# Other distances in SBUF between the split weights and the activations of a float32 decoder layer

### What is the reference?

```python
def reference(x, norm_g, w_in, b_in, ..., w_branch, w_out, w_ff1, w_ff2):
    for l in range(DEPTH):
        h = rms_norm(x, norm_g[l, 0])
        p = h @ w_in[l] + b_in[l]
        (a_u, a_v, b_q, b_k, b_v, b_z, b_beta, b_dec, c_q, c_k, c_v, gates) = split_columns(p)
        a_u = jax.nn.gelu(a_u, approximate=False)
        a_v = layer_norm(jax.nn.gelu(a_v, approximate=False), sgu_ln_g[l], sgu_ln_b[l])
        y_a = chunked_spatial_gating(a_u, a_v, w_spatial[l], b_spatial[l])
...
        o = gated_delta_rule(dq, dk_, dv_, beta, g).astype(x.dtype)
        o = rms_norm(o, dn_norm_g[l]) * jax.nn.silu(b_z.reshape(bsz, s, DN_HEADS, DN_HEAD_DIM))
        y_b = o.reshape(bsz, s, BRANCH_WIDTH)
...
        y_c = stick_breaking_attention(...)
        branches = jnp.stack([y_a, y_b, y_c], axis=0)
        proj = jnp.einsum('nbsw,nwd->bsnd', branches, w_branch[l])
        gate = jax.nn.sigmoid(gates.reshape(bsz, s, N_BRANCHES, D_MODEL))
        mixed = jnp.sum(gate * proj, axis=2) @ w_out[l]
        x = x + rms_norm(mixed, norm_g[l, 1])
        h = rms_norm(x, norm_g[l, 2])
        f = jnp.square(jax.nn.relu(h @ w_ff1[l])) @ w_ff2[l]
        x = x + rms_norm(f, norm_g[l, 3])
    return x
```

### What was edited?

Only declarations change. The four tiles of split weights stand in the order w_hi0, w_lo0, w_hi1, w_lo1 in place of w_hi0, w_hi1, w_lo0, w_lo1, with unused tiles of 64, 96, 128 and 64 bytes in a partition behind them, and bd_sub (128 bytes) stands ahead of w_raw in place of behind bd_egc. No instruction is added, removed or moved.

```diff
         up_incl, up_strict, lo_incl = consts[:, C_UPI, :], consts[:, C_UPS, :], consts[:, C_LOI, :]
+        bd_sub = sb("bd_sub", [P, 4, NCH])
         w_raw = [sb(f"w_raw{s}", [P, KT * P]) for s in range(2)]
-        w_hi = [sb(f"w_hi{s}", [P, KT, P], f32r) for s in range(2)]
-        w_lo = [sb(f"w_lo{s}", [P, KT, P], f32r) for s in range(2)]
+        w_hi, w_lo = [], []
+        for s, (hi_gap, lo_gap) in enumerate(((16, 24), (32, 16))):
+            w_hi.append(sb(f"w_hi{s}", [P, KT, P], f32r))
+            sb(f"gap_hi{s}", [P, hi_gap])
+            w_lo.append(sb(f"w_lo{s}", [P, KT, P], f32r))
+            sb(f"gap_lo{s}", [P, lo_gap])
         act_hi = sb("act_hi", [P, KT, S], f32r)
         act_lo = sb("act_lo", [P, KT, S], f32r)
         bd_g = sb("bd_g", [P, 4, NCH])
         bd_beta = sb("bd_beta", [P, 4, NCH])
         bd_gc = sb("bd_gc", [P, 4, NCH])
         bd_egc = sb("bd_egc", [P, 4, NCH])
-        bd_sub = sb("bd_sub", [P, 4, NCH])
```

### Where does the old version spend its time?

One profiled execution on the slowest core, in us unless ns is written; L12 is line 12 of the kernel. 1 busy time (PEld: TensorE's weight loads), 2 busy tenths in 40 slices (PEclk: granted clock), 3 DMA queues, 4 the chain that ended last, 5 costly groups with the idle time before them and its releaser, 6 DMA issues.

```text
span 1863.7 us, 24534 instructions
## 1 busy us (share of the span) xinstructions
PE 1836.7 (99%) x9100; PEld 1470.9 (79%) x9100; DVE 1137.2 (61%) x1711; ACT 845.8 (45%) x1408; POOL 40.0 (2%) x63
## 2 busy tenths in 40 slices
PE   9999999999999999999999999999999999999998
PEld 7887777777787878788787778888788878877786
DVE  6724565676646555532545554787787776656767
ACT  6315555554453443533343334556443445424452
POOL 0000000000101010100000000000000000000000
PEclk9999999999999999999999999999999999999999
DMA  5232131322322232132534444553456577777867
GB/s 193 90 124 104 51 108 52 114 86 79 136 102 91 83 110 83 54 113 83 189 124 155 142 144 136 181 182 123 153 184 211 198 244 250 248 251 240 261 206 253
DMA packets 113349, 276.41 MB, mean 148 GB/s; under 512 B 12432, under 2 KB 12496, under 8 KB 113232
## 3 DMA queue, kind: packets, MB, share of 16 engines
q1 hardware_dynamic: 110928, 270.66, 42.6%
q10 hardware_dynamic: 2304, 4.20, 0.6%
HBM read 196.14 MB, written 78.68 MB: 147 GB/s over the span
## 4 chain that ended last, share of the span: by engine, by line
PE 87%; DVE 6%; DMA 4%; issue 1%; ACT 1%; SPq 0%; DVEq 0%; ACTq 0%
PE gemm L385 11%; PE gemm L387 11%; PE gemm L386 11%; PE gemm L793 3%; PE gemm L794 3%; PE gemm L795 3%; DMA w_raw<-w_stream 2%; PE z L1985 2%; PE z L1745 2%; PE z L1989 2%; PE z L1988 2%; PE gemm L1942 2%; PE gemm L1944 2%; PE gemm L1943 2%; PE dn L1767 2%
## 5 line engine op out<-in xcount | busy, mean ns | idle before, releaser
L385 PE MATMUL gemm<-act_hi,w_hi 128*128 128x512 f32 x832 | 351.4, 422 | 0.5 <-issue 0.5
L387 PE MATMUL gemm<-act_hi,w_lo 128*128 128x512 f32 x832 | 327.8, 394 | 0.0
L386 PE MATMUL gemm<-act_lo,w_hi 128*128 128x512 f32 x832 | 326.7, 393 | 0.0
L363 DVE TENSOR_TENSOR w_lo<-w_raw,w_hi 128x1024 fp32r<-128x1024 f32 x114 | 139.6, 1224 | 178.5 <-ACT w_hi L359 153.2
L431 ACT ACTIVATE stage<-gemm,cols 128x512 f32<-128x512 f32 x104 | 71.5, 688 | 259.6 <-PE gemm L387 255.9
L387 PEld LDWEIGHTS gemm<-act_hi,w_lo 128*128 128x128 f32 x832 | 157.2, 189 | 35.2
L385 PEld LDWEIGHTS gemm<-act_hi,w_hi 128*128 128x128 f32 x832 | 158.1, 190 | 31.9 <-issue 6.7
L386 PEld LDWEIGHTS gemm<-act_lo,w_hi 128*128 128x128 f32 x832 | 158.3, 190 | 29.0 <-issue 3.3
L359 ACT ACTIVATE w_hi<-w_raw 128x1024 fp32r<-128x1024 f32 x102 | 107.3, 1052 | 32.3 <-PE gemm L795 15.5
L2181 DVE TENSOR_TENSOR_SCAN a_P<-a_keep,a_P,a_floor 128x512 f32<-128x512 f32 (+3 forms) x96 | 94.0, 1007 | 37.6 <-ACT a_keep L1251 37.3
L793 PE MATMUL gemm<-act_hi,w_hi 128*128 128x512 f32 x256 | 101.0, 395 | 0.5 <-DVE w_lo L363 0.4
(11 more groups left out here) (486 smaller groups left out, 4099.3 us busy)
## 6 DMA issues: line engine op xcount, KB each, us to landing
w_raw<-w_stream SPq DMA_DIRECT2D x142, 512.0 KB, 4.3
projections<-stage SPq DMA_DIRECT2D x60, 512.0 KB, 2.9
w_raw<-w_stream SPq DMA_DIRECT2D x112, 256.0 KB, 4.3
hidden_quarters<-mixed SPq DMA_DIRECT2D x92, 256.0 KB, 3.9
sum_x<-hidden_quarters SPq DMA_DIRECT2D x50, 256.0 KB, 4.0
gate<-projections SPq DMA_DIRECT2D x48, 256.0 KB, 2.7
f_t<-hidden_quarters SPq DMA_DIRECT2D x44, 256.0 KB, 4.7
d_in<-projections SPq DMA_DIRECT2D x12, 512.0 KB, 5.9
```

The source lines that it names most:

```text
L363: nc.vector.tensor_tensor(w_lo[s][:], w_raw[s][:].rearrange("p (k c) -> p k c", k=KT), w_hi[s][:].bitcast(f32), ALU.subtract).then_inc(lo_ ...
L385: nc.tensor.matmul(g_bank[hf][:], w_hi[s][:, k, :], a_hi[:, k, t], start=(k == 0), stop=False)
L386: nc.tensor.matmul(g_bank[hf][:], w_hi[s][:, k, :], a_lo[:, k, t], start=False, stop=False)
L387: last = nc.tensor.matmul(g_bank[hf][:], w_lo[s][:, k, :], a_hi[:, k, t], start=False, stop=(k == KT - 1))
```

### How fast was the old version?

| | before |
|---|---|
| time, median of 3 runs | 1861.64 us (1860.62 to 1865.35) |
| the profiled execution: its own time, span | 1865.45 us, 1863.7 us |
| TensorE matmul busy | 1836.7 us (99%), 9100 matmuls |
| TensorE weight load busy | 1470.9 us (79%) |
| VectorE, ScalarE, GpSimd busy | 1137.2 (61%), 845.8 (45%), 40.0 us (2%) |
| mean granted TensorE clock | 0.996 |
| chain that ended last | PE 87%, DVE 6%, DMA 4%, issue 1%, ACT 1% |

### Did it help?

Slower: a run takes 0.58% more time than it did.

| | before | after |
|---|---|---|
| time, median of 4 runs | 1862.56 us (1860.62 to 1865.35) | 1873.99 us (1871.02 to 1875.55) |
| ratio of the times | | 1.0058, 95% interval 1.0038 to 1.0078 |
| profiled execution, span | 1863.7 us | 1873.8 us |
| TensorE matmul busy | 1836.7 us | 1849.2 us |
| VectorE, ScalarE, GpSimd busy | 1137.2, 845.8, 40.0 us | 1138.3, 846.0, 39.9 us |

What follows compares the result with a forecast made beforehand. The prediction took TensorE to bound the kernel, number of matmuls times start pitch. From 1861.6 us it took 12 us for pre, y and q products reaching the faster pitch, giving 1850 us, range 1838 to 1882.

Steps and rivals of the forecast that it cites:

- The kernel's time goes by TensorE's pitch alone: Whole kernel: TensorE busy 1836.7 of 1863.7 us, so time is number of matmuls times start pitch; nothing else moves.
- The two pitches come from the tiles' places and not from what VectorE does beside them: 128x512 products: 227 ns on act, 232 on ya, laid to byte distances from weights; were VectorE the cause, nothing changes.
- bd_sub in front brings every tile into the fast class, 11 to 13 us: Products of pre, y and q, some 2200, join act_hi's class and lose 5 to 6 ns each: 11 to 13 us.
- The new distances are harmless: Weight tiles 352, 288, 192 and 64 bytes from activations: assumed to cost nothing, 128 bytes being the bad distance.
- The strongest way to the other side: Only aligned distance fast; gaps cost roughly 3800 act_hi and act_lo products 6 ns each: 23 us, 1884 us; slower overall 0.31.

### Why was the prediction wrong?

The prediction was 1850 us in a range of 1838 to 1882, with slower at 0.31; measured were 1873.99 us, on the other side of before. The range was wide enough to hold both signs, so that it holds the measured time says nothing for the mechanism.

**The main cause.** The four gaps put the split weights 352, 288, 192 and 64 bytes (beyond whole kilobytes) from the activations. Before, that distance was a multiple of 256 bytes for the 3834 products counted in the trace whose moving tile is act_hi or act_lo, and they followed each other at 228.2 ns; after, at 231.9 ns: 14.0 us. With the gaps and the new order of the weight tiles alone the kernel took 1877.15 us; with bd_sub alone in front 1849.76 us; with bd_sub in front, a single gap of 256 bytes and the new order 1851.79 us, so the size of the gaps and not the order does it.

**"The kernel's time goes by TensorE's pitch alone": right.** Its busy time rose by 12.5 us while VectorE's and ScalarE's stayed within 1.1 us and the clock at 0.996. The distances from start to start alone give 10.7 us, and the spans differ by 10.1 us.

**"The two pitches come from the tiles' places and not from what VectorE does beside them": right.** 227 and 232 ns were read as two classes of distance, zero and 128 bytes. Shifting all activations by 128 bytes against the weights moved the groups looked at from 389 to 395 ns mean duration; shifting weights and activations together by 32 bytes left 227 ns. VectorE was busy 1137 to 1138 us in the three kernels (bd_sub in front alone, with the 128 bytes, with the 32 bytes), and its work was the same, so it does not make the difference.

**"bd_sub in front brings every tile into the fast class, 11 to 13 us": right in itself.** Alone it brought 12.4 us (1862.17 to 1849.76 us). The count behind it came near by luck: 2200 products of pre, y and q against the weights were estimated, 384 of pre, 576 of y and about 1250 of q. The program has 288, 720 and 720 of them, 1728 in all, and 384 more in the slow class that were not counted: 288 of act against the weight tiles s_hi and s_lo, and 96 of pre whose weights lie in the act tiles.

**"The new distances are harmless": the step that failed.** The trace before held only two distances, 0 and 128 bytes modulo 256, and the prediction took the one known to be slow as the exception. It was the fast one that is special. A common gap of 64 bytes cost 10 us over the aligned layout measured beside it (1861.73 against 1851.79 us), one of 128 bytes 28 us (1878.02 against 1849.76 us), and the four gaps with the new order 24 us (1873.99 us). So the y, pre and q products won about 1 ns each instead of 5 to 6, and the products of act_hi and act_lo lost 3.7 ns each, which the sum had at nothing.

**The strongest way to the other side was the one that came, and mis-sized.** "Only the aligned distance is fast" was priced at 6 ns for each of 3800 products, 23 us. Even the distance of 128 bytes costs the act products only 4.6 ns in the mean (232.5 against 227.9 ns), and these four cost them 3.7. The small wins of the other groups, 3 us, came off: 10.7 us by the starts, 11.4 us by the medians.

The Trainium skill, on the page "TensorE: Matmul & The Clock Gate", section "Step-by-step: what each phase is for", says that the weight load and the moving operand have independent read ports and that loading the next weights takes no read bandwidth from the running matmul. By that alone the tiles' places should not matter. Here they do, and the measurement decides: with 128 bytes the same products take 232.5 ns against 227.9. Whether it is the two reads that get in each other's way, and what in the memory causes it, was not tried; only the dependence on the distance is shown. Nor is it shown why 64 bytes costs about a third of what 128 does (1.7 against 5.0 ns in the mean over all products against w), nor which of the gaps' distances costs what.

### What carries over to other kernels?

In a kernel that is a full stream of matmuls with a weight load ahead of every one (here 9100 loads for 9100 matmuls), place all weight and moving tiles at distances that are multiples of 256 bytes in a partition, and check it after every small tile that is put between them: here five tiles of 128 bytes cost 12 us of 1862. When one group of equal products is a few ns slower than another, compute the tiles' addresses from the declarations before blaming other engines. When a trace holds only one good and one bad value of a parameter, do not take a third for good: run it alone, apart from the part of the change that is understood. And look at more than one stretch before a pitch is called typical: with the gap of 64 bytes the same products ran at 233 ns in one stretch and at 229 or 230 in nearly all others.

### What did the runs show of the hardware?

- The time between the starts of 128x512 float32r products depends on the distance in SBUF between weight and moving tile: 227 ns in a steady stretch at multiples of 256 bytes (227.6 in the mean over all products against w), 229.3 in the mean at 64 bytes beyond such a multiple, 232.6 at 128, 230 to 235 by weight tile with the four mixed distances.
- 256 bytes are as good as 0, and a shift of 32 bytes that all tiles share changes nothing: 227 ns in the same stretch.
- Away from multiples of 256 bytes the distances from start to start repeat in patterns, and one kernel can show two of them for the same tiles: with 64 bytes 226, 229, 232 ns in most stretches, and 233, 233, 234 ns from 1214 to 1260 us.
- After unaligned products the first three to seven aligned ones can be slow too (up to 236 ns) before they settle at 227; with the gap of 64 bytes, and for q against s in the kernel before, there was no such tail.
